# Third block's first feed-forward projection computed with the features on the partitions

## The diff under test

In the third block only, `up` uses the helper `features_unit`: 128 columns of weights are stationary and the 256 tokens move, so the features lie on the partitions of the result (four blocks of 128 features, two to a bank): 96 matmuls of 256 columns in an iteration. The banks alternate between 4, 5 and 6, 7 by iteration. The relu, the multiplication, the copy to `ah` and the subtraction to `al` work on a pair of blocks instead of on 128 tokens; the transposes are gone, and the copy and the subtraction read the activation from SBUF. `r_sq` leaves the multiplication and is applied to the sum of `down` where it is added to `h`. `down` waits for `al` by unit.

```diff
@@ -298,12 +298,13 @@
             for stage in ("wo", "dn", "gt")[:3 if l < 2 else 2]:
                 RES += [(f"{stage}{l}", n, b) for n in range(2) for b in range(2)]
         added = Order(sem("added"), RES)
-        up_done = Order(sem("up_done"), [(l, j) for l in range(3) for j in range(ffn_shape[l][0])])
+        up_done = Order(sem("up_done"), [(l, j) for l in range(2) for j in range(ffn_shape[l][0])])
         act_e = Order(sem("act_e"), ITS)
         act_a = Order(sem("act_a"), ITS)
-        a_turned = Order(sem("a_turned"), ITS)
+        a_turned = Order(sem("a_turned"), [k for k in ITS if k[0] < 2])
         a_hi = Order(sem("a_hi"), ITS)
         a_lo = Order(sem("a_lo"), ITS)
+        s_up2 = sem("up_blocks_done")
         s_dve = sem("dve_own")
         s_act = sem("act_own")
         s_pool = sem("pool_own")
@@ -714,6 +715,24 @@
                         squares_and_turns(f"wo{l}", name, 0)
                         squares_and_turns(f"wo{l}", name, 1)
                     split_to(u + 2 + 3)
+                    if l == 2:
+                        for i in range(2):
+                            if i == 0:
+                                act.wait_ge(s_up2, 3 * j + 2)
+                            else:
+                                used(act, u + 1)
+                            if j >= 1:
+                                wait(act, act_a, 2, j - 1, i)
+                            nc.scalar.activation(e_s[:, i, :], bank[4 + 2 * (j % 2) + i][:, :],
+                                                 ACT.Relu).then_inc(act_e.sem, 1)
+                        split_to(u + 2 + (dn if j else 0) + 3)
+                        for i in range(2):
+                            wait(act, act_a, 2, j, i)
+                            if j >= 1:
+                                used(act, first["down", 2, j - 1] + i)
+                            nc.scalar.activation(ah[:, 512 * i:512 * i + 512], a_s[:, i, :],
+                                                 ACT.Copy).then_inc(a_hi.sem, 1)
+                        continue
                     for b in range(TB):
                         if j == 0:
                             wait(act, rooted, name)
@@ -721,12 +740,8 @@
                             wait(act, up_done, l, j)
                         else:
                             used(act, u + 1)
-                        if l < 2:
-
-                            ins = nc.scalar.activation(e_s[:, b, 0:256], up_bank(j, b)[:, 0:256], ACT.Tanh,
-                                                       scale=r_half[:, LATER.index(name), b:b + 1])
-                        else:
-                            ins = nc.scalar.activation(e_s[:, b, :], up_bank(j, b)[:, :], ACT.Relu)
+                        ins = nc.scalar.activation(e_s[:, b, 0:256], up_bank(j, b)[:, 0:256], ACT.Tanh,
+                                                   scale=r_half[:, LATER.index(name), b:b + 1])
                         ins.then_inc(act_e.sem, 1)
                     split_to(u + 2 + (dn if j else 0) + 3)
                     for b in range(TB):
@@ -1078,6 +1093,37 @@
                 score(l, s)
                 apply(l, s)
 
+            def feed_forward_2(up_2):
+                n_it, kt, dn = ffn_shape[2]
+                first_unit(up_2(0, 0), "ffn2", (1, 2))
+                run(up_2(0, 1))
+                for b in range(TB):
+                    for c in range(2):
+                        wait(pe, added, "wo2", c, b)
+                for j in range(1, n_it + 1):
+                    if j < n_it:
+                        if j >= 2:
+                            for i in range(2):
+                                wait(pe, act_a, 2, j - 2, i)
+                        run(up_2(j, 0))
+                        run(up_2(j, 1))
+                    for d in range(dn):
+                        w_hi, w_lo = (w.rearrange("p (k n) -> p k n", k=2) for w in unit(first["down", 2, j - 1] + d))
+                        last = j == n_it and d == dn - 1
+                        parts = [(b, k, n) for b in range(TB) for k in range(2) for n in range(2)]
+                        if last:
+                            parts = [(b, k, n) for n in range(2) for b in range(TB) for k in range(2)]
+                        wait(pe, a_lo, 2, j - 1, d)
+                        for at, (b, k, n) in enumerate(parts):
+                            cols = slice(S * (2 * d + k) + b * P, S * (2 * d + k) + (b + 1) * P)
+                            ins = three(bank[2 * b + n][:, :], (ah[:, cols], al[:, cols]),
+                                        (w_hi[:, k, 512 * n:512 * n + 512], w_lo[:, k, 512 * n:512 * n + 512]),
+                                        j == 1 and d == 0 and k == 0, last and k == 1)
+                            if at == 7:
+                                ins.then_inc(s_used, 1)
+                            elif last and k == 1:
+                                ins.then_inc(summed.sem, 1)
+
             def feed_forward(l):
                 n_it, kt, dn = ffn_shape[l]
                 name = f"ffn{l}"
@@ -1091,11 +1137,17 @@
                                                   a_s[:, b, k * P:(k + 1) * P], ident[:, :])
                     ins.then_inc(a_turned.sem, 1)
 
+                def up_2(j, kh):
+                    return features_unit(first["up", 2, j] + kh, kh, pair(4 + 2 * (j % 2)), True, slice(X0, XP), name,
+                                         fine=True, signal=s_up2)
+
                 def up(j, kh):
                     banks = [up_bank(j, b) for b in range(TB)]
                     return tokens_unit(first["up", l, j] + kh, kh, banks, name, 0, 1, signal=up_done.sem,
                                        fine=(j, kh) == (0, 0))
 
+                if l == 2:
+                    return feed_forward_2(up_2)
                 for b in range(TB):
                     wait(pe, added, f"wo{l}", 0, b)
                 first_unit(up(0, 0), name, (1, 4))
@@ -1435,8 +1487,13 @@
                 for n in range(2):
                     for b in range(TB):
                         done(n, b)
-                        nc.vector.tensor_tensor(h[:, b, 512 * n:512 * n + 512], h[:, b, 512 * n:512 * n + 512],
-                                                bank[2 * b + n][:, :], ALU.add).then_inc(added.sem, 1)
+                        half = (slice(None), b, slice(512 * n, 512 * n + 512))
+                        if stage == "dn2":
+                            nc.vector.scalar_tensor_tensor(out=h[half], in0=bank[2 * b + n][:, :],
+                                                           scalar=r_sq[:, LATER.index("ffn2"), b:b + 1], in1=h[half],
+                                                           op0=ALU.mult, op1=ALU.add).then_inc(added.sem, 1)
+                        else:
+                            nc.vector.tensor_tensor(h[half], h[half], bank[2 * b + n][:, :], ALU.add).then_inc(added.sem, 1)
                         if name:
                             wait(dve, added, stage, n, b)
                             scale_half(name, b, n)
@@ -1562,6 +1619,20 @@
                         turns_lo(name, 1)
                         late_roots(name, EPS if l < 2 else EPS_2, 0.5 if l < 2 else 1.0)
                     split_to(u + 2 + (1 if j == 0 else 3))
+                    if l == 2:
+                        for i in range(2):
+                            wait(dve, act_e, 2, j, i)
+                            if j >= 1:
+                                wait(dve, a_lo, 2, j - 1, i)
+                            nc.vector.tensor_tensor(a_s[:, i, :], e_s[:, i, :], bank[4 + 2 * (j % 2) + i][:, :],
+                                                    ALU.mult).then_inc(act_a.sem, 1)
+                        split_to(u + 2 + (dn if j else 0) + 3)
+                        for i in range(2):
+                            wait(dve, a_hi, 2, j, i)
+                            cols = slice(512 * i, 512 * i + 512)
+                            nc.vector.tensor_tensor(al[:, cols], a_s[:, i, :], ah[:, cols].bitcast(F32),
+                                                    ALU.subtract).then_inc(a_lo.sem, 1)
+                        continue
                     for b in range(TB):
                         wait(dve, act_e, l, j, b)
                         if l < 2:
@@ -1570,10 +1641,6 @@
                                                                 in1=up_bank(j, b)[:, 0:256], op0=ALU.add, op1=ALU.mult))
                             nc.vector.scalar_tensor_tensor(out=a_s[:, b, 0:256], in0=e_s[:, b, 256:512],
                                                            scalar=r_sq[:, i_, b:b + 1], in1=up_bank(j, b)[:, 256:512],
-                                                           op0=ALU.mult, op1=ALU.mult).then_inc(act_a.sem, 1)
-                        else:
-                            nc.vector.scalar_tensor_tensor(out=a_s[:, b, :], in0=e_s[:, b, :],
```

(1 more changed line is left out.)

## What the kernel has to compute

```python
D_FF = 4 * D_MODEL          # D_MODEL = 1024, 256 tokens
...
hn = rms_norm(h, norm_mlp_g[layer])
a = jnp.square(jax.nn.relu(jnp.einsum('bld,df->blf', hn, w_ff1[layer])))
h = h + jnp.einsum('blf,fd->bld', a, w_ff2[layer])
...
h = rms_norm(h, final_norm_g)
```

## The kernel as it stood

| what | value |
|---|---|
| median of 3 runs | 1049.91 us (1049.12 to 1051.7) |
| profiled execution, its own time | 1049.74 us |
| span of the profiled execution | 1047.8 us |
| TensorE matmuls busy (PE) | 1004.1 us, 96% of the span |
| TensorE weight loads busy (PEld), overlapping PE | 857.5 us, 82% |
| VectorE busy (DVE) | 643.9 us, 61% |
| ScalarE busy (ACT) | 497.6 us, 47% |
| transposes of the activations, L1090, 800 us to the end | 64 |
| 890.69 to 913.40 us, one iteration of the third feed-forward | PE busy 22.71 of 22.71 us, DVE 11.87, ACT 9.84, DMA share 0.55, granted clock 1.00 |

### Profiler output for the unedited kernel

The page is one execution under the profiler, slowest core; times in us unless marked ns, Lnnn a source line. Parts: engine busy times, 40 slices in busy tenths (PEclk is TensorE's granted clock), DMA queues, the critical chain, the costliest instruction groups (busy, mean ns, idle before and its releaser), DMA issues.

```text
span 1047.8 us, 13887 instructions
## 1 busy us (share of the span) xinstructions
PE 1004.1 (96%) x5549; PEld 857.5 (82%) x5549; DVE 643.9 (61%) x990; ACT 497.6 (47%) x728; POOL 126.4 (12%) x207
## 2 busy tenths in 40 slices
PE   6998799999999999999999999999999899999996
PEld 5988678888888898887888888888889778888885
DVE  6766667655566775554665555578654777555553
ACT  6465445444443655454544444455654354444431
POOL 5000399620000000000000000012500000000000
PEclk9899899999999999999999999999999999999998
DMA  9833368956556454333376655545642237555510
GB/s 268 279 121 123 89 150 197 272 193 201 167 195 196 159 190 159 121 121 95 133 239 196 193 176 194 198 138 176 202 145 97 81 121 244 197 164 197 192 50 40
DMA packets 112575, 174.78 MB, mean 167 GB/s; under 512 B 5944, under 2 KB 73536, under 8 KB 112512
## 3 DMA queue, kind: packets, MB, share of 16 engines
q1 hardware_dynamic: 106224, 165.69, 49.5%
q0 software_dynamic: 6272, 8.21, 3.3%
q10 hardware_dynamic: 16, 0.00, 0.0%
HBM read 172.83 MB, written 1.05 MB: 166 GB/s over the span
## 4 chain that ended last, share of the span: by engine, by line
PE 79%; DVE 10%; ACT 6%; issue 3%; DMA 1%; SPq 0%; DVEq 0%; ACTq 0%
PE bank L902 24%; PE bank L904 24%; PE bank L903 24%; DVE wl L1358 4%; ACT wh L582 2%; PE bank L1090 2%; ACT prob L658 1%; PE bank L1012 1%; DMA raw<-in_da_w_qkv_dram 1%; DVE prob L1463 1%; PE bank L917 1%; PE bank L1067 1%; PE bank L1042 1%; ACT pt L675 1%; DVE xl L1426 1%
## 5 line engine op out<-in xcount | busy, mean ns | idle before, releaser
L1358 DVE TENSOR_TENSOR wl<-raw,wh 128x2048 fp32r<-128x2048 f32 x154 | 355.4, 2314 | 229.2 <-ACT wh L582 229.1
L582 ACT ACTIVATE wh<-raw 128x2048 fp32r<-128x2048 f32 x154 | 292.0, 1910 | 107.5 <-PE bank L904 102.1
L902 PE MATMUL bank<-wh,xh 128*128 128x512 f32 (+1 forms) x792 | 302.0, 381 | 5.7 <-DVE xl L1426 4.8
L903 PE MATMUL bank<-wl,xh 128*128 128x512 f32 (+1 forms) x792 | 296.5, 374 | 0.0
L904 PE MATMUL bank<-wh,xl 128*128 128x512 f32 (+1 forms) x792 | 296.4, 374 | 0.0
L902 PEld LDWEIGHTS bank<-wh,xh 128*128 128x128 f32 x792 | 149.8, 189 | 31.8 <-issue 5.4
L904 PEld LDWEIGHTS bank<-wh,xl 128*128 128x128 f32 x792 | 149.5, 189 | 27.4
L903 PEld LDWEIGHTS bank<-wl,xh 128*128 128x128 f32 x792 | 149.9, 189 | 25.3
L902 PE MATMUL bank<-wh,ah 128*128 128x512 f32 x320 | 127.4, 398 | 0.0
L904 PE MATMUL bank<-wh,al 128*128 128x512 f32 x320 | 125.1, 391 | 0.0
L903 PE MATMUL bank<-wl,ah 128*128 128x512 f32 x320 | 124.8, 390 | 0.0
(11 more groups left out here) (227 smaller groups left out, 900.0 us busy)
## 6 DMA issues: line engine op xcount, KB each, us to landing
raw<-in_w_ff_dram SPq DMA_DIRECT2D x32, 1024.0 KB, 5.2
raw<-in_ffn_w_gate_dram SPq DMA_DIRECT2D x44, 512.0 KB, 4.1
raw<-in_ffn_w_up_dram SPq DMA_DIRECT2D x44, 512.0 KB, 5.0
raw<-in_ffn_w_down_dram SPq DMA_DIRECT2D x22, 1024.0 KB, 5.0
raw<-in_na_w_qkv_dram SPq DMA_DIRECT2D x12, 1024.0 KB, 5.3
raw<-in_w_in_dram SPq DMA_DIRECT2D x12, 1024.0 KB, 5.2
raw<-in_da_w_qkv_dram SPq DMA_DIRECT2D x11, 1024.0 KB, 11.3
raw<-in_ple_w_gate_dram SPq DMA_DIRECT2D x8, 1024.0 KB, 5.1
```

Of the source, the lines that this page charges most:

```text
L582: nc.scalar.activation(wh[:, i % RING, :], raw[:, i % RAW, :], ACT.Copy).then_inc(s_hi, 1)
L902: nc.tensor.matmul(dst, lh, rh, start=start, stop=False, skip_group_check=True)
L903: nc.tensor.matmul(dst, lh, rl, start=False, stop=False, skip_group_check=True)
L1358: nc.vector.tensor_tensor(wl[:, i % RING, :], raw[:, i % RAW, :], wh[:, i % RING, :].bitcast(F32), ALU.subtract).then_inc(s_lo, 1)
```

## On the chip

Change in run time: -0.2%.

| | kernel before | kernel after |
|---|---|---|
| median | 1051.11 us, 12 runs (1048.86 to 1053.01) | 1048.67 us, 12 runs (1046.01 to 1050.57) |
| ratio, after to before | | 0.998, 95% interval 0.9971 to 0.999 |
| profiled execution, its own time | 1049.74 us | 1046.01 us |

The change makes the kernel faster by 0.2%; the medians lie 2.44 us apart. The gain is small but clear of the noise, by an interval from 0.1 to 0.3%.

What follows compares the result with a forecast made beforehand. The prediction took TensorE's own queue to bound the kernel in the third feed-forward: 1049.9 - 7.8 (transposes) + 5.1 (narrow matmuls) + 0.4 (start) = 1047.6 us, with 1045.8 to 1049.8 us in 8 cases of 10.

Steps and rivals of the forecast that it cites:

- The transposes: TensorE's queue, third feed-forward: eight transposes in each of eight iterations go, 0.97 us an iteration, giving back 7.8 us.
- The narrow matmuls: Third feed-forward's first projection: 96 matmuls of 256 columns replace 48 of 512, losing 0.64 us an iteration, 5.1 us in eight.
- The start: Start of the third feed-forward: the new form needs both token halves before its first matmul, adding 0.4 us.
- The multiplication by the root at the residual: At the residual addition: lengthens only the last of four additions a little; no size given.
- No new wait in the steady iterations: Relu, product, copy and subtraction have nearly two projection units more time than before, so no new wait is expected.
- The strongest way to end slower: Second projection: 16 units each wait 0.35 us for copy and subtraction, 5.6 us more, 1053.2 us; over 0.3% slower: 0.09.

## Looking back

### Why the prediction was right, but for one of its reasons

The main cause of the outcome: TensorE was busy through the whole third feed-forward, before and after but for one short wait, so the kernel's time moved by what its own queue won and lost there. It lost the transposes, worth 7.69 us, and took on narrow matmuls, worth 5.14 us, and a wait near the start, 0.31 us. The difference is 2.24 us, which is what the stage became shorter (182.52 to 180.28 us, from its first matmul to the start of its last). The three parts are steps from kernel to kernel between these two, so they have to add up; that each is what it is called rests on what each step changed. The kernel's time fell from 1051.11 to 1048.67 us, a ratio of 0.998 (0.9971 to 0.999).

- The transposes were priced at 0.97 us in an iteration, 7.8 us in all, by the length of a stretch with them against the pace of the matmuls alone. With the first projection made wide again and the turning left out, the stage took 7.69 us less than before the change; with transposes of a constant put into the changed kernel, that nobody waited for, it took 7.39 us more than the changed kernel's. Right, and it shows that they cost queue time and not waiting.
- The narrow matmuls were priced at 0.120 us against half of 0.2266, 5.1 us in all, by the distance of starts in an earlier projection with the same layout. With every wide matmul of the first projection in that kernel without turning made as two narrow ones, and nothing else changed, the stage took 5.14 us more. Right, and the layout itself costs nothing: with the tokens stationary the narrow matmuls kept the same 0.12 us as with the weights stationary.
- The start was priced at 0.4 us by a wait of 0.35 us seen in the earlier projection, and the reason given was mis-told in one point. The prediction spoke of both token halves being needed before the first matmul. Those were there in time: the first matmul stands 0.23 us behind the 512-column matmul before it, the usual distance. The delay is ahead of the second unit, where the last turned part of the input had not yet been split: two starts lie 0.36 us apart instead of 0.12, and the matmul behind is 0.07 us late as well. The changed kernel's stage was 0.31 us longer than that of the kernel with narrow matmuls and the old start. That the size came near is partly luck. The 0.35 us was idle time after a modelled end; by distance of starts, 0.63 us in place of 0.12, that earlier wait cost 0.51 us, and how late a split comes differs from place to place.
- The multiplication by the root at the residual was expected to matter little. From the start of the last matmul to the end of the span it took 9.98 us before and 10.02 after.
- No new wait in the steady iterations was expected: each is 22.42 us long with TensorE busy in all of it, and the activations are split ten microseconds before the second projection reads them.
- The strongest way to end slower, a wait of 0.35 us at each of the 16 units of the second projection (1053.2 us), did not happen: with the activations ready that early, no such wait stands in the trace.
- The time came out 1.1 us above the 1047.6 us that were named. The level of the runs is enough to account for it: with the result the kernel before measured 1051.11 us, 1.2 more than the 1049.91 of the three runs that the sum started from. The sum itself named 2.3 us less than before; the medians lie 2.44 apart.

What stands behind the price of a narrow matmul is open. At a granted clock of 1.00, 0.2266 us for 512 columns and 0.120 us for 256 give a line of 0.4164 ns for a column, which is the upper of the two clock levels (2.4 GHz), with 0.0134 us left over for each matmul. Twice as many matmuls pay that twice: 48 x 0.0134 = 0.64 us in an iteration. But the remainder is not the same at every width. The kernel before also has matmuls of 272 columns, at the same granted clock:

```profile
732.95 0.29 PE L904 MATMUL bank<-xh,wl 128*128 128x272 f32 x1
...
737.76 0.29 PE L904 MATMUL bank<-xh,wl 128*128 128x272 f32 x1
```

There are 39 distances between these two starts, 0.1233 us each; the line would give 0.1267. So the price holds for the two widths that were measured, and not as a fixed cost of any matmul. Every matmul here has a weight load of its own, in both layouts. In the first projection of one iteration the loads are busy for 11.51 of 11.51 us in the changed kernel, and for 9.01 of 10.88 us in the kernel with that projection wide and the turning left out. Whether the narrow distance is set by the matmuls or by their loads isn't separated by these runs.

The Trainium skill, in "TensorE: Matmul & The Clock Gate", section "Back-to-back issue gap", gives N/2.4 + 2.5 ns for the isolated distance of matmuls at the full clock. By that, 512 columns would take 215.8 ns and 256 columns 109.2, and the narrow form would lose an estimated 96 x 0.1092 - 48 x 0.2158 = 0.12 us in an iteration, 1.0 us in eight, in place of 5.1. That formula is for matmuls without a weight load between them, and the matmuls here have one each: these traces show 226.6 and 120 ns. What is left over beyond the columns is five times as large at these two widths, and the measurement decides.

### What to carry to other kernels

Where TensorE is busy without a break, price a change of layout by the distance of matmul starts in a stretch of the same kernel that already has the new shape, and count what is removed by the length of a stretch and not by the busy time of the instructions. A layout that saves transposes but halves the moving operand makes twice as many matmuls, and 256 columns took more than half of the time of 512: here 5.14 of 7.69 us went back that way. Look for a form that drops the transposes and keeps 512 columns moving before expecting the whole of it; where the tokens are the moving operand and a launch has 256 of them, features on the partitions can't have it.

### What the runs showed of the hardware

A group of four transposes costs more than its own place in the queue. In the kernel before, in the third feed-forward, the matmul behind such a group started 0.36 us after the group's first transpose, and the twelve matmuls of 512 columns from there to the next group took 2.85 us instead of 12 x 0.2266 = 2.72, so a quarter of the group's 0.49 us shows up as slower matmuls. The first of them stands 0.31 us ahead of the second in place of 0.227. With transposes of a constant put back into the changed kernel, the same two starts again lay 0.31 us apart. Summing the transposes' own records misleads the other way: 64 of them are listed with 271 ns each, 17.3 us, and 9.4 us of busy time once their overlaps are taken out, for a cost of 7.69 us, because they overlap each other and the matmuls around them.
